# New homes and a new order for the late weight loads of a fused decoder layer

### What does this kernel compute?

```python
a = rms_norm(h, ln1_g)                        # h: (1, 512, 1024)
proj = a @ w_in                               # queries, 3 sets of keys and values, gates, window q, k, v
o_n = nsa_attention(...)                      # compress(): gelu(flat @ w1) @ w2
o_s = swa_attention(...)
h = h + concat([o_n, o_s]) @ w_out            # w_out: 1024 x 1024
hn = rms_norm(h, ln2_g)
q = (hn @ peer_wq).reshape(B, T, 8, 2, 128)   # peer_wq: 1024 x 2048
s = einsum('bthcd,hcnd->bthcn', q, keys)      # 128 keys per half
# top 16 of each half, 256 sums, top 16 of those: 128 experts of 16384 per token
act = gelu(einsum('cd,ced->ce', hn, u[experts]))
h = h + einsum('ce,ced->cd', softmax_gate * act, v[experts])
return rms_norm(h, lnf_g)
```

### What does the change do?

The output weights get a region of their own, where the split operands of the key and value projections were (`x_hi`, `x_lo`), and the rows of `u` follow them there. The two norm gains get a region behind it, in place of the one that the NSA distances used. Of the four groups of router weights, the first two load into the home of `w_q` and the last two into that of `w1`. SyncE loads the keys ahead of the output weights; output weights and gains are issued when the last key projection and the four value projections are done, the first router groups when the query projection is done, the last ones when the hidden layer of the compression is done. The scratch of the dot products moves to the values' tile, and VectorE's wait for the second peer query goes. Bytes, matmuls and the number of transfers stay as they are.

```diff
--- before.py
+++ after.py
@@ -116,15 +116,12 @@
     diag_r = part(r1, KD * SEQ, SEQ)
     squares, square_sum = part(r1, KD * SEQ, 2, SEQ), part(r1, KD * SEQ + D, SEQ)
     w1 = r1[:, :].rearrange("p (l v c) -> p l v c", v=2, l=LP)
-    wq_ab = [part(r1, i * KD * 512, KD, 512) for i in range(2)]
     w_q = part(r2, 0, KD, D)
-    wo = part(r2, 0, KD, D)
-    u_rows = part(r2, 0, U_RING, D)
+    wq = [part(r, i * KD * 512, KD, 512) for r in (r2, r1) for i in range(2)]
     blocks = part(r4, 0, 2, LP, 2 * NB)
     raw_kv = [part(r4, 2 * LP * 2 * NB + i * WRAP, WRAP) for i in range(2)]
     h_rep, hn = part(r4, 0, D), part(r4, D, HALF)
     hT = part(r4, D + HALF, PAIRS, P)
-    products = part(r1, 0, D)
     rest = part(r4, 2 * D + 256, 2, NK)
     cand, crest = part(r4, 2 * D + 512, TOPK * TOPK), part(r4, 2 * D + 768, TOPK * TOPK)
 
@@ -155,7 +152,6 @@
     kcT = sb("kcT", [P, NB])
     vc = sb("vc", [NB, 2, HD])
     t_n = sb("t_n", [P, 2, SEQ])
-    gain2, gainf = t_n[:, 0, :], t_n[:, 1, :]
     t_c = sb("t_c", [P, PAIRS, NB])
     nsink = sb("nsink", [P, PAIRS])
     r5 = sb("r5", [P, KD * V_COLS])
@@ -183,7 +179,10 @@
         k_hi, k_lo = sb1("k_hi", [P, 2, KD, P]), sb1("k_lo", [P, 2, KD, P])
         k_landed = sb1("k_raw", [P, 2, KD, P], F32)
         v_hi, v_lo = sb1("v_hi", [P, KD, V_COLS]), sb1("v_lo", [P, KD, V_COLS])
-    wq_cd = sb("wq_cd", [P, 2, KD, 512])
+    wo = sb("wo", [P, KD, D])
+    u_rows = wo
+    gains = sb("gains", [P, 2, HALF])
+    gain2, gainf = gains[:, 0, :], gains[:, 1, :]
     v_rows = sb("v_rows", [P, V_RING, D])
     hot, q_peer = sb("hot", [P, 16, TOPK]), sb("q_peer", [P, 2, P])
     q_nat, hid = v_rows[:, 0, 0:HALF], v_rows[:, 0, HALF:HALF + CMP_HID]
@@ -191,9 +190,9 @@
     t_s = v_rows[:, 3, 0:2 * SWA_KEYS].rearrange("p (s k) -> p s k", s=2)
     cprobsT = v_rows[0:NB, 3, HALF:D].rearrange("p (j q) -> p j q", j=PAIRS)
     qT = v_rows[:, 4, :].rearrange("p (j s q) -> p j s q", j=PAIRS, s=2)
-    zeros = vals[:, :, :].rearrange("p t c -> p (t c)")[:, 0:P]
+    vals_flat = vals[:, :, :].rearrange("p t c -> p (t c)")
+    zeros, products = vals_flat[:, 0:P], vals_flat[:, 0:D]
     probsT = v_rows[:, 5, :].rearrange("p (s c q) -> p s c q", s=2, c=TT)
-    wq = wq_ab + [wq_cd[:, i] for i in range(2)]
     k_raw = [k_landed[:, 0], k_landed[:, 1], t_n[:, :, :].rearrange("p s (k c) -> p (s k) c", c=P)]
     ps = ctx.enter_context(nc.psum_tensor("ps", [P, 8, 512], F32))
 
@@ -288,17 +287,17 @@
             sp.wait_ge(S["rstd_spread"], 1)
             load(w1[:, w1_half(1)], w["w1"][1].rearrange("p (l v c) -> p l v c", v=2, l=LP // 2), w1_in[1])
             load(w2[:, :, :, :], w["w2"].rearrange("p (v h c) -> p v h c", v=2, h=2), w2_in)
-            sp.wait_ge(S["q_made"], 1)
-            load(wo, w["w_out"].rearrange("p (k c) -> p k c", k=KD), wo_in)
             load(keys[:, :, :, :], w["keys"].rearrange("p (h c n) -> p h c n", h=2 * PAIRS, c=2), keys_in)
-            sp.wait_ge(S["hid_made"], 1)
+            sp.wait_ge(S["projected"], 5)
+            sp.wait_ge(S["v_made"], TT)
+            load(wo[:, :, :], w["w_out"].rearrange("p (k c) -> p k c", k=KD), wo_in)
+            load(gains[:, :, :], w["gains"].rearrange("p (a c) -> p a c", a=2), gains_in)
             for i in range(PAIRS):
+                if i == 0:
+                    sp.wait_ge(S["q_made"], 1)
                 if i == 2:
-                    sp.wait_ge(S["projected"], 5)
-                    sp.wait_ge(S["v_made"], TT)
+                    sp.wait_ge(S["hid_made"], 1)
                 load(wq[i], w["wq"][i].rearrange("p (k c) -> p k c", k=KD), wq_in[i])
-            sp.wait_ge(S["shifted"], STEPS)
-            load(t_n[:, :, :], w["gains"].rearrange("p (a c) -> p a c", a=2), gains_in)
             for a in range(OUT_PARTS):
                 sp.wait_ge(S["f_done"], a + 1)
                 cols = slice(a * HALF // OUT_PARTS, (a + 1) * HALF // OUT_PARTS)
@@ -1107,7 +1106,6 @@
             finish_mean(4, S["h_summed"], S["h_mean"])
             route(0)
             dve.wait_ge(S["h_spread"], 4)
-            dve.wait_ge(S["pq_made"], 2)
             for n in range(TILES):
                 dot(n)
                 if n % BATCH == 1 and n >= BATCH:
```

### What does the profiler show before the change?

The page is one execution under the profiler, slowest core; times in us unless marked ns, Lnnn a source line. Parts: engine busy times, 40 slices in busy tenths (PEclk is TensorE's granted clock), DMA queues, the critical chain, the costliest instruction groups (busy, mean ns, idle before and its releaser), DMA issues.

```text
span 344.6 us, 3143 instructions; the slowest of 8 cores (328.8 to 344.6 us)
## 1 busy us (share of the span) xinstructions
PE 226.4 (66%) x1000; PEld 104.7 (30%) x1000; DVE 169.8 (49%) x465; ACT 90.4 (26%) x208; POOL 158.4 (46%) x150
## 2 busy tenths in 40 slices
PE   6999999999998500571536454645665455655773
PEld 6688993658646300330101010101101110101110
DVE  1878411567314970039972464943444984343501
ACT  3664431475513000040124100211400111400230
POOL 0105080110001787013688873677871478877510
PEclk9899999999999955597675555565555585555599
DMA  6999992999970899907499999999999899999981
GB/s 188 299 333 328 342 313 72 379 289 323 338 257 2 253 308 340 308 11 239 116 319 335 315 338 336 300 312 322 316 338 320 275 304 326 335 319 347 412 345 42
DMA packets 23919, 97.31 MB, mean 282 GB/s; under 512 B 2656, under 2 KB 3168, under 8 KB 22752
## 3 DMA queue, kind: packets, MB, share of 16 engines
q0 software_dynamic: 18432, 67.12, 58.9%
q1 hardware_dynamic: 5472, 30.01, 26.6%
HBM read 96.85 MB, written 0.26 MB: 282 GB/s over the span
## 4 chain that ended last, share of the span: by engine, by line
PE 31%; POOL 15%; issue 14%; DMA 12%; DVE 12%; another core or an unknown queue 11%; ACT 2%; SPq 0%; POOLq 0%; DVEq 0%
POOL v_rows L796 8%; POOL r L796 7%; DMA r<-in_u,expert 7%; DMA v_rows<-in_v,expert 3%; PE ps L323 3%; PE ps L381 3%; PE ps L331 3%; PE ps L332 3%; PE ps L552 2%; PE ps L351 2%; PE ps L398 2%; PE ps L437 2%; DVE r L1011 2%; PE ps L586 2%
## 5 line engine op out<-in xcount | busy, mean ns | idle before, releaser
L586 PE MATMUL ps<-v_rows,rstd_b 128*64 128x512 f32 x256 | 105.4, 923 | 81.4 <-DMA v_rows<-in_v,expert 37.2
L1011 DVE CUSTOM_DVE_ANT_0 r<-r 128x1024 f32<-128x1024 f32 x64 | 78.5, 1227 | 59.0 <-DMA r<-in_u,expert 39.9
L796 POOL DMA_INDIRECT r<-in_u,expert x64 | 71.9, 1124 | 61.2 <-DVE act_in L1011 41.8
L796 POOL DMA_INDIRECT v_rows<-in_v,expert x64 | 67.8, 1060 | 20.0 <-issue 16.2
L586 PEld LDWEIGHTS ps<-v_rows,rstd_b 128*64 128x64 f32 x256 | 19.5, 185 | 167.1 <-issue 121.8
L737 ACT ACTIVATE rstd_b<-tabs,wgt 128x64 f32<-128x64 f32 x64 | 20.2, 343 | 140.8 <-PE ps L586 58.9
L749 POOL TENSOR_TENSOR stat<-stat,half 128x1 f32<-128x1 f32 x3 | 1.7, 555 | 41.3 <-DVE stat L854 41.3
L559 PE MATMUL ps<-small,q_rows 128*128 128x128 f32 x8 | 2.0, 338 | 24.5 <-ACT q_rows L716 24.5
L331 PE MATMUL ps<-x_lo,k_hi 128*128 128x512 f32 (+1 forms) x40 | 15.2, 388 | 0.0
L332 PE MATMUL ps<-x_hi,k_lo 128*128 128x512 f32 (+1 forms) x40 | 15.0, 382 | 0.0
L323 PE MATMUL ps<-x_hi,k_hi 128*128 128x512 f32 (+1 forms) x40 | 11.3, 397 | 2.5 <-ACT x_hi L632 2.5
(11 more groups left out here) (179 smaller groups left out, 332.6 us busy)
## 6 DMA issues: line engine op xcount, KB each, us to landing
r<-in_w_q SPq DMA_DIRECT2D x8, 512.0 KB, 12.4
r<-in_w SPq DMA_DIRECT2D x2, 2048.0 KB, 18.8
r<-in_w_out SPq DMA_DIRECT2D x1, 4096.0 KB, 13.9
r<-in_wq SPq DMA_DIRECT2D x2, 2048.0 KB, 15.4
wq_cd<-in_wq SPq DMA_DIRECT2D x2, 2048.0 KB, 26.7
r<-in_xT SPq DMA_DIRECT2D x8, 256.0 KB, 6.5
k_raw<-in_w_k SPq DMA_DIRECT2D x3, 512.0 KB, 8.1
r<-in_w_v SPq DMA_DIRECT2D x1, 1376.0 KB, 14.3
```

The costliest lines, as they stand in the source:

```text
L586: mm = pe.matmul(ps[g * OWN:(g + 1) * OWN, MIX_BANK, :], spread[:, n % 4, :], v_rows[:, n % V_RING, g * HALF:(g + 1) * HALF], start=False, ...
L796: pool.indirect_dma_start(rows, None, table, bass.IndirectOffsetOnAxis(ap=expert[:, n // TOPK, n % TOPK:n % TOPK + 1], axis=0)).then_inc(g ...
L1011: dve.tensor_tensor_reduce(products, u_rows[:, n % U_RING, :], h_rep, 1.0, 0.0, ALU.mult, ALU.add, act_in[:, n:n + 1]).then_inc(S["dotted" ...
```

### How long did it take before?

| | |
|---|---|
| measured, median of 3 | 350.41 us (348.70 to 351.89) |
| span of the profiled execution, its slowest core (core 3) | 344.6 us |
| spans of the eight cores | 328.8 to 344.6 us |
| TensorE matmuls, VectorE, ScalarE, GpSimd busy | 66%, 49%, 26%, 46% |
| bytes moved per core, mean rate | 97.31 MB, 282 GB/s |
| of these the gathers (q0) | 67.12 MB |
| first gather of core 3 issued | 111.48 us |

### What did the forecast say?

The prediction took TensorE to set the pace where the change acts, with 27.14 us of ScalarE's wait uncertain. It summed 350.4 us less 0 on core 3, less 1 to 1.4 on others, to 349.2 us, range 341 to 354.

### What happened to the run time?

Change in run time: -1.0%.

| | before | after |
|---|---|---|
| median of 20 executions | 350.75 us (348.70 to 354.77) | 349.17 us (343.56 to 355.85) |
| ratio, after to before | | 0.990, 95% interval 0.9865 to 0.9934 |
| median ratio of all executions | | 0.9955 |
| span of the profiled execution | 344.6 us (core 3) | 349.4 us (core 5) |

The kernel became slightly faster, by 0.5% (medians of all executions) to 1% (the ratio).

The account below looks back on a forecast made before the run.

Parts of the forecast that it names:

- TensorE sets the pace up to the residual add: From 60 to 102 us on core 3, TensorE, not loads, sets the pace; loads ending some 7 us earlier buy nothing.
- the sum: Whole kernel: 350.4 us less 0 on core 3, less 1 to 1.4 on others, so about 349.2 us.
- the slowest core's own path: Core 3, residual add to gain multiply: the multiply runs straight behind the sum of squares, so the path gains 0.
- what a core that waits gets back: At the gain multiply, waits of 0.91 us (core 0) and 1.36 us (core 7) go; gathers start about 1 us earlier.
- the dropped wait of VectorE: VectorE's wait for the second peer query: dropping it costs nothing, as that group was done when the first gather landed.
- the slower side: At gather start, more cores begin at once; ScalarE's 27 us wait grows or hits a later copy: 356 us, slower chance 0.14.

### Why was the prediction right in its number, and where its working was not?

**What was measured, and its cause.** The change took the median from 350.75 to 349.17 us, 0.5%, with a ratio of 0.990 (0.9865 to 0.9934). It is this small because the part that the change moves doesn't set the time: TensorE sets the pace up to the residual add, and behind it the slowest core stands 27 us at a copy of ScalarE, before and after. The main cause of the gain that there is, by three partial kernels, is that the 0.5 MB of norm gains, which stood last in the queue of loads, now land before VectorE's gain multiply needs them. Before, the loads of core 0 still ran at 342 GB/s from 95 to 103 us and five of eight cores waited for the gains, by 0.63 to 1.52 us; after, 18 GB/s were left in that stretch and no core waited. On a chip where the kernel before took 350.43 us, the old order of loads in the new homes took 349.9 us, and four cores waited again; with nothing but early gains added to the old kernel it was 348.6 us, though the queue of loads was as busy as ever; with the whole change but late gains it was 348.55 us, since the queue had emptied by then. What counts is when the gains land, by whichever way.

**How it reaches the slowest core isn't shown.** In each of the three profiles in which gains were awaited and the cores kept their clock ahead of the residual add, the core that ended last had not waited: core 3 in the old kernel, core 5 with the old order in the new homes, core 1 in the old kernel with idle waits of ScalarE. In the last of these the other lagging core did wait, by 0.50 us, and took 10.4 us from residual add to first gather against 9.8 us with the change, but it ended 1.8 us ahead of core 1. Even so the lagging core 5 ended sooner over all executions of the partial kernels: its median span was 348.4 us in the old kernel and 348.0 us with the old order, 346.6 us with early gains and 345.5 us with the emptied queue.

**Right by luck: the sum.** The forecast found that the slowest core gains nothing and that the cores that gain 1 to 1.4 us end some 11 us ahead of it. By that reasoning the time stays at 350.4 us, as nothing that an early core saves shows in the slowest one. The sum took 1.2 us off all the same, and 349.17 us was measured against its 349.2. The small size of the effect was reasoned out; that last 1.2 us wasn't.

**Foreseen: TensorE sets the pace up to the residual add.** The forecast said that loads which end some 7 us earlier, near 95 us, buy nothing there. They ended some 5 us earlier, by about 96 us on the slowest core of the profile where it had been about 101. TensorE was busy 41.51 us of the 42 us from 60 to 102 us before and 41.90 us after. The filled gap of the DMA engines (73 to 280 GB/s from 52 to 60 us) only made the next idle one longer.

**Foreseen in the profiles: the slowest core's own path stays.** It went from residual add to multiply in 2.31 us before and 2.32 us after. That "its path gains nothing" was too strict for the time, as the spans of core 5 above show.

**Mis-sized: what a core that waits gets back.** The forecast took the wait alone, 0.91 us on core 0 and 1.36 us on core 7. From residual add to first gather it was 11.27 us on core 0 and 11.68 us on core 7 before and 9.82 us on every core after, so 1.45 and 1.86 us; on the other three that waited it was 0.7 to 1.6 us. To the fourth copy of peer queries it was 25.1 us on core 7, against 22.0 us where ScalarE isn't held up: 3.1 us. The term that was left out is TensorE's clock. On core 0 the late multiply delays ScalarE's copy, TensorE idles for 1.43 us, and its granted clock from 111 to 116 us is 0.70 instead of 1.00; 32 matmuls took 4.76 us instead of 3.62. This term doesn't always fall due: core 6 waited longest, 1.52 us, its TensorE idled 2.04 us, and its clock stayed at 1.00. In the profiles of the four kernels with late gains, 10 of the 17 cores that waited 0.39 us or more show the slower matmuls, and the length of the wait doesn't say which.

**Foreseen: the dropped wait of VectorE and the moved buffers are worth nothing.** The kernel with the new homes, the dropped wait and the old order took 349.9 us beside 350.43. In the old kernel VectorE was at its own routing work until 119.3 us on core 3, long after the second group of peer queries was done at 112.6 us.

**Not realised: the slower side.** The wait of 27.14 us ahead of ScalarE's third copy of peer queries was expected neither to vanish nor, in the likeliest case, to grow. It was 27.45 us after. It sets the end: in the profiles with this wait the slowest core ended 11 to 17 us behind the median core of the other die, and 30 us where it had a lower granted clock besides (0.81 from 40 to 100 us), and so most of what the change saves lies on cores that finish early. With GpSimd held after its first two gathers it vanished on all cores, and the median span of the lagging core 5 fell from 347.3 to 344.0 us; but the hold cost the six others 7 to 13 us each, all cores ended close together, and the slowest core's time was 349.37 us. So the wait needs gathers in flight. Moving ScalarE's instructions by 16 and by 48 places left it at the same copy (27.4 and 26.9 us on core 1), so a block of instructions that arrives late isn't borne out. Why it strikes on all cores of one die and on none of the other stays open.

**Also open** is the exact size. The medians give 0.5% for the whole change, 0.5% for early gains alone and 0.5% for the whole order but late gains. On another chip the changed kernel with idle waits was 0.4% below the old kernel and 0.8% below the old kernel with the same idle waits, and these two old kernels, which should be alike, lay 1.3 us apart. The effect is of the size of such differences. No profile shows a lagging core that gains more than 0.6 us up to its first gather, while the medians fell by 1.4 to 2.7 us. The rest may come through the other cores or through the later clock, and neither was measured by itself.

### What carries over to other kernels?

A small load that a short chain needs goes ahead of the megabytes that are needed later: here moving the 0.5 MB of gains alone gave as much, by medians, as moving 12 MB of weights with them. An idle piece of DMA in front of a compute-bound stage is no gain by itself; ask who waits for the last load in the queue. A saving on cores that end early isn't a saving on the slowest one and doesn't belong in the sum. And a wait of 1 us ahead of TensorE can cost more than itself: read the granted clock behind it.

### What did the runs show of the hardware?

- The cores of one die show an unexplained wait of ScalarE once gathers are in flight, while the other die shows none: 27.12 and 17.48 us on cores 5 and 7 and 9 to 10 us on cores 4 and 6 after, 26.81, 22.65, 10.37 and 8.10 us on cores 3, 1, 0 and 2 before. At the third copy the odd cores of that die wait longer than the even ones in each profile that has the wait. Some cores wait again at the fourth copy, core 6 after by 11.42 us. The die differs between the profiles. All inputs of the copy were there: on core 3 before, its last matmul had ended by 118.1 us and the copy began at 140.75 us.
- A wait of 1.36 us for a transfer cost 3.1 us on one core, behind which the granted clock was 0.71 over 5 us; a wait of 1.52 us on another core cost 1.6 us, with the clock at 1.00.
- The 0.5 MB of gains took 16.7 us to land on core 0 when issued last, behind router weights that were still loading, 8.4 us when issued last behind a queue with an earlier start, and 3.5 us when issued ahead of the output weights.
